# One 512-column matmul over both parts of the activations, in three long sums

## The diff under test

In the three sums, a block product becomes two matmuls. The first has `whi` as weights and moves 512 columns, the `hi` and the `lo` part of one activation block, so that whi x hi and whi x lo land in the two halves of a bank; the second adds wlo x hi to the half that holds whi x hi. Each pair of parts is laid out as one tensor so that one access pattern reaches both. The halves are added when the bank is read: in the SSD output product ScalarE copies the right half to `so32` and VectorE adds the left to it; in the two MLP sums VectorE adds the right half to `xres`, waits for that, and then adds the left as before. A bank of the SSD product is free for TensorE after the first VectorE addition.

```diff
@@ -144,9 +144,9 @@
     kvt = place("kvt", [P, 4, T], f32, A0 + 16 * KB)
     vtok = place("vtok", [P, NT, T], f32, A0 + 20 * KB)
     xcv = place("xcv", [P, NC_, T], f32, A0 + 22 * KB)
-    sslo = place("sslo", [P, ND, T], f32r, A0 + 22 * KB)
+    ss_parts = place("ss_parts", [P, 24 + ND, T], f32r, A0 + 22 * KB)
+    sslo, sshi = ss_parts[:, 0:ND], ss_parts[:, 24:24 + ND]
     zt = place("zt", [P, ND, T], f32, A0 + 46 * KB)
-    sshi = place("sshi", [P, ND, T], f32r, A0 + 46 * KB)
     xtok = place("xtok", [P, NT, DI], f32, A0 + 62 * KB)
     mghi = place("mghi", [P, KD, T], f32r, A0 + 62 * KB)
     mglo = place("mglo", [P, KD, T], f32r, A0 + 70 * KB)
@@ -189,8 +189,8 @@
     so32 = place("so32", [P, 2, T], f32, TMP)
     mg32 = place("mg32", [P, 2, T], f32, TMP + 2 * KB)
 
-    fhi = place("fhi", [P, FF1 // P, T], f32r, A0)
-    flo = place("flo", [P, FF1 // P, T], f32r, A0 + 32 * KB)
+    f_parts = place("f_parts", [P, 2, FF1 // P, T], f32r, A0)
+    fhi, flo = f_parts[:, 0], f_parts[:, 1]
     fr = place("fr", [P, 2, 512], f32, A0 + 64 * KB)
     ff = place("ff", [P, 2, 512], f32, A0 + 68 * KB)
     sqn = place("sqn", [P, KD, T], f32, A0 + 82 * KB)
@@ -370,7 +370,7 @@
         uses("ga", 4, ga_out)
         uses("ao", 4, ta_done)
         uses("gs", 4, gs_out)
-        uses("so", 8, so_out)
+        uses("so", 8, so_out, 2, -1)
         uses("wo", 4, x_new, 2)
         uses("m1", 16, fr_done)
         uses("m2", 8, x_new, 1, KD)
@@ -863,6 +863,11 @@
 
 
             for i in range(8):
+                out_of(FIRST["so"] + i)
+                if i >= 2:
+                    act.wait_ge(mg_done, i - 1)
+                nc.scalar.activation(so32[:, i % 2, :], gemm_bank[(USE["so"] + i) % 2][:, T:2 * T],
+                                     ACT.Copy).then_inc(mgh_done, 1)
                 if i < 7:
                     split(FIRST["so"] + i + 1 + AHEAD)
                 act.wait_ge(mg_done, i + 1)
@@ -1516,21 +1521,25 @@
                 dve.wait_ge(gemm_done, FIRST["so"] + i + 1)
                 if i >= 2:
                     dve.wait_ge(mgl_done, i - 1)
+                dve.wait_ge(mgh_done, 2 * i + 1)
                 nc.vector.tensor_tensor(out=so32[:, i % 2, :], in0=gemm_bank[(USE["so"] + i) % 2][:, 0:T],
+                                        in1=so32[:, i % 2, :], op=ALU.add).then_inc(so_out, 1)
+                dve.wait_ge(so_out, 2 * i + 1)
+                nc.vector.tensor_tensor(out=so32[:, i % 2, :], in0=so32[:, i % 2, :],
                                         in1=gsd[:, i, :], op=ALU.mult).then_inc(so_out, 1)
-                dve.wait_ge(so_out, i + 1)
+                dve.wait_ge(so_out, 2 * i + 2)
                 nc.vector.tensor_tensor(out=mg32[:, i % 2, :], in0=so32[:, i % 2, :], in1=tat[:, i, :],
                                         op=ALU.add).then_inc(mg_done, 1)
                 if i < 7:
                     split(FIRST["so"] + i + 1 + AHEAD)
-                dve.wait_ge(mgh_done, i + 1)
+                dve.wait_ge(mgh_done, 2 * i + 2)
                 nc.vector.tensor_tensor(out=mglo[:, i, :], in0=mg32[:, i % 2, :],
                                         in1=mghi[:, i, :].bitcast(f32), op=ALU.subtract)\
                   .then_inc(mgl_done, 1)
                 if i in (2, 5):
                     modulation(19 if i == 2 else 20)
 
-            def add_block(u, half, b, gate):
+            def block_added(u, half, b, gate):
 
                 p = gemm_bank[u % 2][:, half * T:(half + 1) * T]
                 if gate is None:
@@ -1538,7 +1547,10 @@
                 else:
                     ins = nc.vector.scalar_tensor_tensor(out=xres[:, b, :], in0=p, scalar=gate,
                                                          in1=xres[:, b, :], op0=ALU.mult, op1=ALU.add)
-                ins.then_inc(x_new, 1)
+                return ins
+
+            def add_block(u, half, b, gate):
+                block_added(u, half, b, gate).then_inc(x_new, 1)
 
             dve.wait_ge(mod_done, 3)
             for i in range(4):
@@ -1594,6 +1606,8 @@
                     if b >= 2:
                         running_square(2, b - 1)
                     dve.wait_ge(gemm_done, FIRST["m2"] + i + 1)
+                    step(block_added(USE["m2"] + b, 1, b, mod[:, 40 + b:41 + b]))
+                    after()
                     add_block(USE["m2"] + b, 0, b, mod[:, 40 + b:41 + b])
             weighted_second(2, KD - 1)
 
@@ -1856,6 +1870,8 @@
                 split(FIRST["dn"] + i + AHEAD)
                 while done < KD and (22 * (done + 1) - 1) // CB <= i:
                     dve.wait_ge(gemm_done, FIRST["dn"] + i + 1)
+                    step(block_added(USE["dn"] + done, 1, done, None))
+                    after()
                     nc.vector.tensor_tensor(out=oute[:, done, :], in0=gemm_bank[(USE["dn"] + done) % 2][:, 0:T],
                                             in1=xres[:, done, :], op=ALU.add).then_inc(res_done, 1)
                     done += 1
@@ -1883,6 +1899,13 @@
                 mm(out, whi[:, c % RING, w], hi[:, kb, :], start, False)
                 mm(out, whi[:, c % RING, w], lo[:, kb, :], False, False)
                 return mm(out, wlo[:, c % RING, w], hi[:, kb, :], False, stop)
+
+            def parted(c, i, bank, at, hi, both, start, stop):
+
+
+                w = slice(i * P, (i + 1) * P)
+                mm(bank[:, :].rearrange("p (a t) -> p a t", a=2), whi[:, c % RING, w], both, start, False)
+                return mm(bank[:, at:at + T], wlo[:, c % RING, w], hi, False, stop)
 
             def half(name, i, m, hi, lo, turn=None, between=None):
 
@@ -2316,7 +2339,8 @@
                 arrived(c)
                 bank_free(u)
                 for kb in range(ND):
-                    last = product(c, kb, gemm_bank[u % 2][:, 0:T], sshi, sslo, kb, kb == 0, kb == ND - 1)
+                    last = parted(c, kb, gemm_bank[u % 2], T, sshi[:, kb, :], ss_parts[:, kb:kb + 25:24, :],
+                                  kb == 0, kb == ND - 1)
                 last.then_inc(gemm_done, 1)
                 if i == 0:
                     pe.wait_ge(srcol_done, 1)
@@ -2381,7 +2405,8 @@
                             bank_free(u)
                         if m == 0 and kb % per == 0:
                             pe.wait_ge(flo_done, made + kb // per + 1)
-                        last = product(c, b, gemm_bank[u % 2][:, 0:T], fhi, flo, kb, kb == 0, kb == nkb - 1)
+                        last = parted(c, b, gemm_bank[u % 2], 0, fhi[:, kb, :], f_parts[:, :, kb, :],
+                                      kb == 0, kb == nkb - 1)
                     last.then_inc(gemm_done, 1)
 
             long_sums("m2", FF1 // P, 0, 2)
```

## What the kernel has to compute

```python
merged = g_attn * (attn @ w_attn_out[l]) + g_ssd * (ssd @ w_ssd_out[l])
x = x + gate1 * (merged @ w_o[l])

h2 = rms_norm(x, norm2_w[l]) * (1.0 + scale2) + shift2
ff = jnp.square(jax.nn.relu(h2 @ w_mlp1[l])) @ w_mlp2[l]
x = x + gate2 * ff
...
h = h + jnp.einsum('bsf,fd->bsd', jax.nn.silu(gate) * up, w_down[l])
```

## Where the time went without the edit

| | before |
|---|---|
| median of three runs | 920.48 us (916.33 to 924.35) |
| profiled execution's own time | 918.42 us |
| span of the profile | 916.6 us |
| TensorE matmul busy | 889.9 us (97%) |
| TensorE weight load busy | 846.6 us (92%) |
| VectorE busy | 667.7 us (73%) |
| ScalarE busy | 512.0 us (56%) |
| mean granted TensorE clock | 0.998 |
| chain that ended last, matmuls of L1867 | 72% of the span |

### Its profile

The page is one execution under the profiler, slowest core; times in us unless marked ns, Lnnn a source line. Parts: engine busy times, 40 slices in busy tenths (PEclk is TensorE's granted clock), DMA queues, the critical chain, the costliest instruction groups (busy, mean ns, idle before and its releaser), DMA issues.

```text
span 916.6 us, 18116 instructions
## 1 busy us (share of the span) xinstructions
PE 889.9 (97%) x7456; PEld 846.6 (92%) x7456; DVE 667.7 (73%) x918; ACT 512.0 (56%) x696; POOL 79.1 (9%) x56
## 2 busy tenths in 40 slices
PE   6999999899999999998999999999998999999998
PEld 4899999689888889998999999988898999999998
DVE  6877998997699987777866645545886766666642
ACT  2566756577878774345555544346567654544431
POOL 0133000000455430000000000000000000000000
PEclk9999999999999999999999999999999999999999
DMA  9764563767322247483855655544441345555660
GB/s 377 308 243 146 199 211 122 266 213 260 112 86 93 93 135 255 186 298 99 308 192 183 204 207 187 184 148 174 139 138 48 138 146 203 203 183 184 233 204 23
DMA packets 25084, 168.00 MB, mean 183 GB/s; under 512 B 2868, under 2 KB 4532, under 8 KB 5048
## 3 DMA queue, kind: packets, MB, share of 16 engines
q1 hardware_dynamic: 23760, 164.90, 51.1%
q10 hardware_dynamic: 1256, 2.12, 0.7%
HBM read 165.95 MB, written 1.06 MB: 182 GB/s over the span
## 4 chain that ended last, share of the span: by engine, by line
PE 74%; DVE 11%; ACT 8%; issue 4%; DMA 2%; POOL 0%; SPq 0%; DVEq 0%; ACTq 0%; POOLq 0%
PE bank L1867 72%; ACT whi L573 3%; DVE wlo L1110 3%; DVE acc L1155 2%; DMA adas<-w_stream 1%; DVE cvt L1344 1%; ACT kw__113 L825 1%; DMA raw<-w_stream 1%; PE bank L2140 1%; DVE hlo L1213 1%; DVE eb L1435 1%; DVE hn L1207 0%; ACT ew L792 0%; ACT prob L724 0%; DVE sslo L1471 0%
## 5 line engine op out<-in xcount | busy, mean ns | idle before, releaser
L1867 PE MATMUL bank<-hhi,whi 128*128 128x256 f32 (+1 forms) x1364 | 380.7, 281 | 1.2 <-DVE hlo L1213 0.8
L1110 DVE TENSOR_TENSOR wlo<-raw,whi 128x2048 fp32r<-128x2048 f32 (+1 forms) x130 | 298.8, 2299 | 105.9 <-ACT whi L573 103.9
L1867 PE MATMUL bank<-hlo,whi 128*128 128x256 f32 (+1 forms) x1352 | 373.3, 277 | 0.0
L1867 PE MATMUL bank<-hhi,wlo 128*128 128x256 f32 (+1 forms) x1352 | 371.7, 277 | 0.0
L573 ACT ACTIVATE whi<-raw 128x2048 fp32r<-128x2048 f32 (+1 forms) x132 | 251.0, 1901 | 98.7 <-PE bank L1867 59.7
L1867 PEld LDWEIGHTS bank<-hhi,whi 128*128 128x128 f32 (+1 forms) x1364 | 254.8, 187 | 11.4 <-issue 10.4
L1867 PEld LDWEIGHTS bank<-hlo,whi 128*128 128x128 f32 (+1 forms) x1352 | 253.7, 188 | 0.1
L1867 PEld LDWEIGHTS bank<-hhi,wlo 128*128 128x128 f32 (+1 forms) x1352 | 252.6, 188 | 0.0
L1867 PE MATMUL bank<-fhi,whi 128*128 128x256 f32 x432 | 119.2, 276 | 0.0
L1867 PE MATMUL bank<-flo,whi 128*128 128x256 f32 x432 | 119.2, 276 | 0.0
L1867 PE MATMUL bank<-fhi,wlo 128*128 128x256 f32 x432 | 119.2, 276 | 0.0
(11 more groups left out here) (298 smaller groups left out, 1310.8 us busy)
## 6 DMA issues: line engine op xcount, KB each, us to landing
raw<-w_stream SPq DMA_DIRECT2D x147, 1024.0 KB, 4.9
adas<-w_stream SPq DMA_DIRECT2D x8, 1024.0 KB, 8.6
xres<-x_t SPq DMA_DIRECT2D x1, 1024.0 KB, 10.1
out<-oute SPq DMA_DIRECT2D x8, 128.0 KB, 3.5
tabs<-tabs_in_dram ACTq DMA_DIRECT2D x1, 641.0 KB, 8.9
tabs<-tabs_in_dram ACTq DMA_DIRECT2D x1, 512.0 KB, 4.3
hankel<-bucket_rows ACTq DMA_DIRECT2D x1, 512.0 KB, 12.2
cols<-cols_in_dram ACTq DMA_DIRECT2D x1, 325.0 KB, 8.1
```

The source lines that it names most:

```text
L1110: nc.vector.tensor_tensor(out=wlo[:, c % RING, 0:n], in0=raw[:, r % RING, 0:n], in1=whi[:, c % RING, 0:n].bitcast(f32), op=ALU.subtract)\
L1867: return nc.tensor.matmul(out, lhsT, rhs, start=start, stop=stop)
```

## Forecast, written ahead of the run

The prediction took TensorE to bound the kernel where the change acts. A gain of 3.7 to 6.9 us over 560 products, less about 0.5 us at the final output, gave 3 to 6 us faster: 916 us, range 910 to 921.

## On the chip

Change in run time: +0.86%.

The change made the kernel slower: 926.79 us as the median of 13 runs, against 919.28 us for 13 runs of the kernel before. The ratio is 1.0086 with a 95% interval of 1.0058 to 1.0113, or about 7.9 us.

A forecast was written before the change was run, and what follows sets the result against it.

The forecast's parts named there:

- a gain of some 12 ns a product: In the three sums, 560 products: second 256 columns at about 101 ns instead of 113, upper end of 3.7 to 6.9 us.
- 377 ns row: Recorded duration of a 512-column matmul, set against 276 ns for 256 columns to price the second 256 at about 101 ns.
- The gap that was to be saved: In the three sums: a small gap at each change of weights, one fewer per product; 6.7 ns at one cycle a column.
- The lower bound of the gain: Over the three sums' 560 products: 3.7 us, from 6.7 ns saved a product if a column takes one 2.4 GHz cycle.
- The strongest way to a slower end: SSD product: longer serial evictions push VectorE's weight splits behind TensorE; 1 us for each of eight banks, no streaming gain, about 928 us.
- The longer evictions: Three sums: one more VectorE operation per bank, about 0.42 us, plus a ScalarE copy in SSD; all but each sum's last hide.
- the last output: At the kernel's end: the final output waits for two additions instead of one, about 0.5 us.

## Afterwards

### Why the prediction was wrong

**The main cause.** In the changed sums TensorE ran at the slower of two paces, 118 instead of 113.3 ns for 256 columns, and the wider matmul saved nothing to set against that. In the two MLP sums a matmul that moves 512 different float32r columns holds TensorE for 235 ns, and the 256-column matmul behind it for 118.3 ns. A block product so takes 353.3 ns, where the three matmuls of 256 columns took 340 ns. Over 560 products that is 13.3 x 560 = 7.4 us; in the two traces the three sums grew by 7.1 us. The kernel took 926.79 us, about 7.9 us more than before (ratio 1.0086, 1.0058 to 1.0113). With the 512-column matmul cut in two again, and all else of the change kept, a product of these sums took 340 ns and the kernel 919.27 us, against 919.06 us for the kernel before.

The start of the first MLP's long sum in the kernel after shows the change of pace (start us, length us):

```profile
513.36 0.28 PE L1883 MATMUL bank<-hhi,wlo 128*128 128x256 f32 x1
513.47 0.39 PE L1883 MATMUL bank<-f_parts,whi 128*128 128x512 f32 x1
513.70 0.28 PE L1883 MATMUL bank<-f_parts,wlo 128*128 128x256 f32 x1
513.81 0.40 PE L1883 MATMUL bank<-f_parts,whi 128*128 128x512 f32 x1
514.05 0.28 PE L1883 MATMUL bank<-f_parts,wlo 128*128 128x256 f32 x1
```

Up to here the 256-column matmuls follow each other after 113 ns. The first 512-column matmul holds TensorE for 226 ns, twice 113. So does the first one of every MLP sum, in all traces, that was reached at this pace and reads different elements, five in all. From then on it is 118 ns for 256 columns and 235 ns for 512, about twice 118. So at either pace the wide matmul costs what two narrow ones do. The slower pace comes with it: in the four kernels measured with a 512-column matmul (the change; the change with the two parts side by side; with four repeated values in the wide matmul; with zeros as activations) the 256-column ones of all eight MLP sums followed after 118.3 ns, and in the two kernels without it all four sums kept 113.3 ns. One of the eight was reached at 118 ns already. How the wide matmul brings the slower pace is not shown.

**The step that failed.** The prediction forecast 916 us, in a range of 910 to 921; a change within 1%, which it held likeliest, did come, but in the other direction. It let one of three matmul starts go and priced the second 256 columns at 101 ns instead of 113, as the difference of a 377 ns and a 276 ns matmul, a gain of some 12 ns a product. The runs show no gain: the second half cost 226 - 113 = 113 ns at the faster pace and 235 - 118 = 117 ns at the slower one. The prediction also took the pace of 113.3 ns as given, and the other 512 columns of a product lost by that too. Its 377 ns row was of a matmul that reads four elements, each repeated 128 times. The trace of the kernel before held others of the same size that read 512 different elements, and they last longer: `bd,ngsel` at 432 ns in the median and 392 ns at least, `bd,grp` at 390 to 392 ns. Side by side in one stretch of the SSD stage of the kernel after (start us, length us), where their code is that of before:

```profile
235.52 0.38 PE L1883 MATMUL bank<-ind,csr 128*128 128x512 f32 x1
235.74 0.40 PE L1883 MATMUL bank<-bd,ngsel 128*128 128x512 f32 x1
235.97 0.38 PE L1883 MATMUL bank<-ind,csr 128*128 128x512 f32 x1
236.19 0.62 PE L1883 MATMUL bank<-bd,grp 128*128 128x512 f32 x2
236.65 0.28 PE L1883 MATMUL bank<-hhi,whi 128*128 128x256 f32 x1
```

The repeated values hold TensorE for 0.22 us, the different ones for 0.23 us each. For the operand that it looked at, the prediction was nearly right: with four repeated values in the 512-column matmul a product took 333 ns, where it had expected 328. That this kernel took 916.43 us, close to the forecast, says little, since it is one run and the kernel before ran between 915.84 and 920.36 us beside it.

**The gap that was to be saved is no gap per matmul.** The lower bound of the gain took a 256-column matmul of 113.3 ns as 106.7 ns of columns, at a cycle of 2.4 GHz each, and 6.7 ns lost at each change of weights. Had that been so, 512 columns would take 220 ns. They took 226 ns at best and then 235 ns, so the excess grows with the columns read. With repeated values they took 215 ns, although the weight load, the outputs and the bank are the same. Zeros in place of the activations left a product at 352 ns, and the two parts laid in one run of 512 at 353 ns. So neither the values nor the jump between the parts sets the pace. The Trainium skill's "TensorE: Matmul & The Clock Gate", section "Back-to-back issue gap", gives N / 2.4 + 2.5 ns for the isolated gap of warm matmuls, 216 ns for 512 columns. The 215 ns of the repeated values agree with it; the 226 and 235 ns of different float32r columns do not, and here the measurement decides. The Trainium skill's "SBUF — State Buffer", section "Door 1: The DMA port swizzle", says that consecutive accesses to the same 16-byte line get full bandwidth. The 512 elements in one run were as slow as those in two, at 235 ns, so that rule doesn't account for the loss.

**The strongest way to a slower end.** The prediction put it in VectorE's weight splits, held up by longer evictions in the SSD product, and at about 928 us. The time came out near that, but by accident: TensorE runs through that product without idle time, at 235 and 118 ns in the median, although VectorE's busy time there rose from 35.90 to 40.09 us.

**What was right.** TensorE bounds all three sums. The longer evictions hide under the next bank's matmuls, and the last output, which now waits for two additions, comes 0.5 us later, as forecast. VectorE's timeline at the end of the kernel after:

```profile
920.23 0.42 DVE L1546 TENSOR_TENSOR xres<-bank,xres 128x256 f32<-128x256 f32 x1 [4.77 <-PE bank L1883]
920.69 0.42 DVE L1875 TENSOR_TENSOR oute<-bank,xres 128x256 f32<-128x256 f32 x1
```

The second addition starts 0.46 us after the first; from the last matmul to the end it is 3.32 us, where it was 2.86 us.

**What was not foreseen.** The W_o product and the second block's input products, which the change doesn't touch, slowed too, by 0.7 and 1.1 us in the profiled executions, since their 256-column matmuls came after 118 ns instead of 113 ns. In the same pair of executions a wait of the kernel before for a weight chunk hid about 3 us of the loss.

### What to carry to other kernels

Before a matmul is widened to save weight loads, look in the trace for one of the same width and type that reads as many different columns; a row whose moving operand repeats a few values is too fast a measure. Where weight loads already lie under 256-column matmuls that follow each other without idle time, fewer and wider matmuls may save nothing: here 512 columns cost two times 256 at either pace, and the slower pace came with them. Give a price per column and a price per matmul only after two widths of the same kind of operand have been measured, from start to start and not by the recorded durations.

### What the runs showed of the hardware

The same stream of 256-column matmuls runs at either of two paces, 113.3 or 118 ns from start to start, and keeps it for long stretches at a granted clock of 1.00. Among the 512-column matmuls it was 118 ns in every sum of the change. The W_o product, whose code is the same, ran at the faster pace before and at the slower one after the change (ns as least/median/most), and it was slow again in the run with the 512 columns cut in two, whose SSD product had changed between the two paces. By tile, from the two traces:

```profile
L1867 PE MATMUL bank<-mghi,wlo x64: 276/276/283, 392.7 to 414.2; 128*128 128x256 f32 x64
```

```profile
L1883 PE MATMUL bank<-mghi,wlo x64: 281/281/283, 394.3 to 416.5; 128*128 128x256 f32 x64
```

The slower pace was there before the change as well, for instance in the first projections from 46 to 68 us, where all matmuls of a product have 256 columns:

```profile
46.21 0.28 PE L1867 MATMUL bank<-hhi,whi 128*128 128x256 f32 x1
...
49.75 0.28 PE L1867 MATMUL bank<-hhi,whi 128*128 128x256 f32 x1
```

Ten products take 3.54 us there, 354 ns each, as much as a product of the change. What puts a stream into one pace or the other was not settled, nor why reading 512 different columns takes 11 to 20 ns more than reading four repeated ones (226 or 235 ns against 215). The runs show that it is the reading, and that neither the values nor the place of the second part matter. Repeated values hold the array for only 215 ns, 0.42 ns a column, also where the 256-column matmuls beside them run at 118 ns, while the fastest stream of real 256-column matmuls stays at 0.44 ns a column.
